# A decoder layer on one core: the order of the early loads and two scalings is changed

## The chip, the core and the metric

The program runs on one core of one Trainium2 chip. The metric is the device time of one execution in microseconds, here the median of three runs. The core has TensorE (PE, with its weight loads as PEld), VectorE (DVE), ScalarE (ACT), GpSimd (POOL) and SyncE (SP), each with its own instruction stream, and 16 DMA engines. Loads and stores are issued by SyncE, by ScalarE and, in the changed kernel, by GpSimd. Engines meet through semaphores.

## The reference

One decoder layer on 256 tokens of width 1024, in fp32:

```python
h = rms_norm(x, attn_norm)
qa, ka, va, qb, kb, vb = jnp.split(h @ w_in, SPLITS, axis=-1)   # 8 + 8 query heads, 2 + 2 kv heads of 64
# per-head rms norms of q and k, then
o_a = swa_attention(qa, ka, va, swa_sinks, rel_bias[:, :8])     # window 128, learned sinks
o_b = moba_attention(qb, kb, vb, rel_bias[:, 8:])               # one block of 256: causal
mix = concat(rms_norm(o_a, swa_out_norm), rms_norm(o_b, moba_out_norm))
x = x + mix @ w_out
hf = rms_norm(x, ffn_norm)
x = x + hier_moe(hf, ...)      # best of 4 groups, best 2 of its 8 experts, 32 experts of 1024 x 512 x 1024
gate = sigmoid(rms_norm(x, ple_norm) @ w_ple_gate)
x = x + gate * rms_norm(p @ w_ple_proj, ple_out_norm)
```

The scores of both head groups get a bias that depends on the distance of query and key through a table of 32 buckets (`rel_bias`).

## The kernel before

The 256 tokens are two blocks of 128, j = 0 and 1. The whole program is written out by hand for each engine, with waits on semaphores; nothing is scheduled by a planner. What an engine does next is the next line of its stream.

**First stage.** x and w_in (6.3 MB, eight chunks of 128 rows) are loaded by SyncE. TensorE transposes x, multiplies block 0 with w_in (`qkv(0, ...)`, L412), and uses block 1's multiplications (`qkv(1, ...)`, also L412) as filler between the small steps of block 0's attention. Norm gains are folded in later: a gain of a weight's input rows is multiplied into the weight matrix (w_out by L351, w_pg by L384, both on GpSimd), which takes the gains as columns `gT`, transposed from rows `gain_rows` on TensorE (`other_gains`, L427) and copied by DVE (L1000).

**The bias table.** TensorE multiplies the table with a one-hot of the bucket of each distance (`bias_by_distance`, L421), ScalarE copies the result to `v_head` (L795, semaphore `v_ready`), a DMA writes it to `bias_scratch` in HBM (`scr_out`), and another reads it back as `bias`, 16 heads of 256 entries for each of 128 partitions, each partition shifted by one (`bias_in`). DVE adds it to the scores in `softmax_max` (L1080).

**Block 0's attention.** ScalarE squares q and k (`squares`, L802), DVE sums them, GpSimd raises to -0.5 (`rsqrt_heads`, L331: first the k heads, then the q heads), DVE scales k (L1050, L1052), TensorE transposes q and k (L432), and computes scores (L456). Then for each of four head groups: DVE adds the bias and takes the maximum, ScalarE exponentiates, DVE makes the denominators (L1102), GpSimd divides (`probs_scaled`, L362), TensorE transposes the probabilities (L469) and multiplies them with v (L480). The output projection (L499) takes the scaled w_out.

**The queue of SyncE.** x, w_in, then a wait for `v_ready`, the scratch write, two quarters of w_out, the bias table, two quarters of w_out, and the first six of 12 ring slots with expert weights (1 MB each). A quarter of w_out goes to 64 partitions. The other six ring slots lie over w_in and wait for `qkv_mm`. Later come p, w_ple_proj and w_ple_gate (into `w_pg`, 4 MB).

**Routing and experts.** After the projections DVE chooses group and experts (`route`, L1188 to L1217) for block 0 and then block 1; its last operation is `member`. TensorE then ranks the tokens (L611, L613), DVE makes the selection matrix, TensorE gathers the tokens of an expert pair (`gather`, L626) and multiplies them with the pair's weights from the ring (L642 gate and up, L655 down). `n_ready` says that the number of rounds is known. In the loop over 16 pairs, SyncE reloads each ring slot (L284) as soon as TensorE has read it (`slots_read`): 12.6 MB a pair. The gate of the last step (L742) reads the scaled w_pg.

## Time and profile before

| | us |
|---|---|
| median of 3 runs | 690.32 |
| lowest and highest run | 690.26, 691.28 |
| span of the profiled execution | 689.3 |
| busy PE | 636.6 (92%) |
| busy DVE | 154.3 (22%) |
| busy ACT | 127.7 (19%) |
| busy POOL | 49.7 (7%) |

The profile is one execution. All start times below are counted from the span's start. Busy shares are means over the whole program; the stages have different limits, so the timeline and the table of stretches say more.
### The profile page before, as it was taken

What the parts mean: (1) busy time and instruction counts of PE and PEld (TensorE: products, weight loads), DVE (VectorE), ACT (ScalarE), POOL (GpSimd) and SP (SyncE); (2) the same over time, 40 slices, a digit from 0 to 9 for tenths busy, and PEclk for the clock granted to TensorE, in tenths of its full rate; (3) what the DMA queues carried; (4) which work ended last, traced back from release to release, by engine and by line L of the source; (5) the groups of instructions that cost most, each with busy time, mean ns of one, the idle gap of its engine ahead of it and who ended that gap; (6) DMA issues with size and microseconds to landing.
All of it is one profiled execution on the core that took longest, in us unless ns stands there. A gap on an engine that the chain in (4) does not pass through costs nothing.

```text
span 689.3 us, 7834 instructions
## 1 busy us (share of the span) xinstructions
PE 636.6 (92%) x2820; PEld 282.7 (41%) x2820; DVE 154.3 (22%) x335; ACT 127.7 (19%) x261; POOL 49.7 (7%) x50
## 2 busy tenths in 40 slices
PE   6983998979999999999999999999999989898897
PEld 3441554554343434343343434334342424242345
DVE  1051564470131120211112021111111120211122
ACT  0312444221401112010111202011111112010121
POOL 0044224340000000000000000000000000000000
PEclk9996999879999999999999999999999999999999
DMA  8799741708999999999999999999999999999501
GB/s 325 202 260 355 265 166 35 286 1 308 387 387 374 387 387 387 387 387 386 387 387 387 387 387 387 387 387 386 387 386 387 387 387 387 387 387 387 216 16 46
DMA packets 111148, 222.55 MB, mean 323 GB/s; under 512 B 6100, under 2 KB 8700, under 8 KB 111134
## 3 DMA queue, kind: packets, MB, share of 16 engines
q1 hardware_dynamic: 108442, 222.08, 88.8%
q10 hardware_dynamic: 2692, 0.29, 0.3%
q8 instruction: 8, 0.13, 0.1%
q14 instruction: 6, 0.05, 0.0%
HBM read 221.28 MB, written 1.07 MB: 323 GB/s over the span
## 4 chain that ended last, share of the span: by engine, by line
PE 63%; DMA 17%; SPq 9%; ACTq 3%; DVE 3%; issue 2%; ACT 2%; POOL 1%; POOLq 0%; DVEq 0%
PE bank L642 26%; DMA ring<-in_w_exp_gate 12%; PE bank L655 10%; PE bank L678 7%; SPq L284 7%; PE bank L626 6%; PE bank L742 4%; PE bank L499 4%; ACTq L765 3%; DMA wo_space<-in_w_out 3%; DMA ring<-in_w_exp_down 2%; SPq L264 2%; PE bank L412 1%; PE bank L456 1%; DVE wo_space L1286 1%
## 5 line engine op out<-in xcount | busy, mean ns | idle before, releaser
L642 PE MATMUL bank<-ring,wo_space 128*64 128x512 f32 x1024 | 233.0, 597 | 12.5 <-DMA ring<-in_w_exp_gate 8.0
L642 PEld LDWEIGHTS bank<-ring,wo_space 128*64 128x64 f32 x1024 | 71.5, 136 | 157.1 <-issue 155.1
L655 PE MATMUL bank<-ring,wo_space 128*64 128x512 f32 x512 | 113.6, 595 | 1.2 <-DMA ring<-in_w_exp_down 1.2
L1264 DVE TENSOR_TENSOR xs<-xs,bank 128x512 f32<-128x512 f32 x64 | 43.9, 687 | 179.9 <-PE bank L678 179.9
L678 PE MATMUL bank<-wo_space 128*128 128x512 f32 x128 | 67.4, 630 | 0.8 <-ACT wo_space L924 0.8
L626 PEld LDWEIGHTS bank<-wo_space,qh_space 128*128 128x128 f32 x512 | 62.7, 197 | 7.6 <-issue 7.5
L626 PE MATMUL bank<-wo_space,qh_space 128*128 128x128 f32 x512 | 64.4, 281 | 0.0
L655 PEld LDWEIGHTS bank<-ring,wo_space 128*64 128x64 f32 x512 | 35.4, 137 | 67.2 <-issue 65.4
L412 PE MATMUL bank<-ring,xo_space 128*128 128x512 f32 x96 | 44.4, 613 | 1.5 <-DMA ring<-in_w_in 1.5
L326 POOL TENSOR_TENSOR st<-st,neghalf 128x1 f32<-128x1 f32 (+1 forms) x7 | 4.3, 620 | 556.5 <-DVE st L1329 517.5
L1268 DVE COPY wo_space<-bank 128x512 f32<-128x512 f32 x16 | 11.1, 691 | 146.8 <-PE bank L655 146.8
L906 ACT COPY wo_space<-bank 128x512 f32<-128x512 f32 x32 | 18.8, 586 | 128.6 <-PE bank L626 128.6
L914 ACT ACTIVATE wo_space<-bank 128x512 f32<-128x512 f32 x16 | 9.6, 597 | 167.1 <-PE bank L642 167.1
L678 PEld LDWEIGHTS bank<-wo_space 128*128 128x128 f32 x128 | 20.4, 188 | 46.4 <-issue 45.5
L1286 DVE TENSOR_TENSOR wo_space<-wo_space,bank 128x512 f32<-128x512 f32 x16 | 11.0, 688 | 85.4 <-PE bank L642 85.4
L499 PE MATMUL bank<-wo_space,xo_space 128*128 128x512 f32 x64 | 29.0, 598 | 0.7 <-ACT xo_space L842 0.7
L742 PE MATMUL bank<-pg_space,ring 128*128 128x512 f32 (+1 forms) x80 | 27.9, 508 | 0.2 <-ACT ring L958 0.2
L412 PEld LDWEIGHTS bank<-ring,xo_space 128*128 128x128 f32 x96 | 18.2, 197 | 23.4 <-issue 21.4
L918 ACT COPY wo_space<-bank 128x512 f32<-128x512 f32 x16 | 9.4, 586 | 78.7 <-PE bank L664 78.7
L469 PE MATMUL bank<-ident,pg_space 128*128 128x128 f32 x48 | 7.3, 290 | 14.3 <-POOL pg_space L362 14.2
L742 PEld LDWEIGHTS bank<-pg_space,ring 128*128 128x128 f32 x80 | 15.1, 190 | 12.7 <-issue 11.5
L914 ACT ACT_TABLE_LOAD x15 | 19.2, 1283 | 0.7 <-issue 0.5
(163 smaller groups left out, 350.3 us busy)
## 6 DMA issues: line engine op xcount, KB each, us to landing
ring<-in_w_exp_gate SPq DMA_DIRECT2D x64, 1024.0 KB, 14.0
ring<-in_w_exp_up SPq DMA_DIRECT2D x64, 1024.0 KB, 14.2
ring<-in_w_exp_down SPq DMA_DIRECT2D x64, 1024.0 KB, 14.1
ring<-in_w_in SPq DMA_DIRECT2D x8, 768.0 KB, 13.8
wo_space<-in_w_out SPq DMA_DIRECT2D x4, 1024.0 KB, 14.7
pg_space<-in_w_ple_gate SPq DMA_DIRECT2D x1, 4096.0 KB, 13.2
pg_space<-bias_scratch SPq DMA_DIRECT2D x1, 2048.0 KB, 18.8
xs<-in_x SPq DMA_DIRECT2D x2, 512.0 KB, 4.0
```

The lines of the kernel that those rows point to most:

```text
L284: sp.dma_start(slot_of(s), expert_slot(pair, s)).then_inc(slot_in[s], 16)
L412: mm = pe.matmul(bank[:, 3 * j + n, :], xT[j][:, k, :], w_in_sb[:, k, n * 512:(n + 1) * 512], start=(k == 0), stop=(k == KD - 1))
L499: mm = pe.matmul(bank[:, PJ_BANKS[j][g][n], :], oT[j][:, g, i, :], w_out_sb[:, 4 * g + i, n * 512:(n + 1) * 512], start=(i == 0), stop=(i ...
L626: mm = pe.matmul(bank[:, b, (k % 4) * P:(k % 4 + 1) * P], h[:, j, k * P:(k + 1) * P], sel[:, j, :, :].rearrange("p e s -> p (e s)"), start ...
L642: mm = pe.matmul(bank[e * SLOTS:(e + 1) * SLOTS, 2 + part, :], xTe[:, 4 * half + k, e * SLOTS:(e + 1) * SLOTS], w[e][:, k, :], start=(half ...
L655: mm = pe.matmul(bank[e * SLOTS:(e + 1) * SLOTS, 6 + half, :], actT[:, m, e * SLOTS:(e + 1) * SLOTS], w[e][:, m, :], start=(m == 0), stop= ...
L678: pe.matmul(bank[:, 4 * j + n, :], swT[:, j * P:(j + 1) * P], y_sb[:, n * 512:(n + 1) * 512], start=True, stop=True).then_inc(mix_mm, 1)
L742: mm = pe.matmul(bank[:, b, 0:width], xfT[:, j, k, :], w_pg[:, k, c0:c0 + width], start=(k == 0), stop=(k == KD - 1))
L765: actv.dma_start(dst, src).then_inc(s, 16)
L906: actv.copy(xTe[:, 4 * b:4 * b + 4, :].rearrange("p k s -> p (k s)"), bank[:, b, :]).then_inc(xte_ready, 1)
L914: ACTF(silu, bank[:, 2, :], ACT.Silu).then_inc(silu_ready, 1)
L1264: V.tensor_tensor(xn, xn, bank[:, 4 * j + n, :], ALU.add).then_inc(mix_added, 1)
```

## The change

Four things are done.

1. SyncE issues w_out directly behind w_in, without waiting for `v_ready`; the scratch write and the bias table go to ScalarE's queue, which waits for `v_ready` and then for `scr_out`.
2. Five small loads (sinks, the two router weights, the two router biases) move from ScalarE to GpSimd, ahead of its first arithmetic.
3. GpSimd scales the first half of w_out ahead of the rsqrt of block 0 and the second half behind it; before, all of w_out came behind it. For this the gains are transposed sooner (`other_gains` after the third chunk of block 0, into bank 3), and the waits for `gT_ready` and `v_ready` move ahead of block 1's first matmul, which writes that bank.
4. GpSimd's scaling of w_pg also waits for `n_ready`.

```diff
@@ block.sync
-            sp.wait_ge(v_ready, 2)
-            sp.dma_start(scratch.ap().rearrange("(g h) m -> h g m", g=2), v_head).then_inc(scr_out, 16)
             for q in range(4):
-                if q == 2:
-                    sp.wait_ge(scr_out, 16)
-                    toeplitz = bass.AP(scratch, 0, [[1, P], [TOEP, 16], [1, 2 * P]])
-                    sp.dma_start(bias, toeplitz).then_inc(bias_in, 16)
                 g, u = q // 2, q % 2
                 sp.dma_start(w_out_sb[u * HD:(u + 1) * HD, 4 * g:4 * g + 4, :], wo[g, u]).then_inc(wout_in[q], 16)
@@ block.gpsimd
+            small(sinks[:, :], row("swa_sinks"), sinks_in)
...
+            small(r_bias[:, G:G + E], row("b_router_expert"), route_in)
...
+            def scale_w_out(g):
+                for u in range(2):
+                    pool.wait_ge(wout_in[2 * g + u], 16)
+                for k in range(4 * g, 4 * g + 4):
+                    pool.tensor_scalar(w_out_sb[:, k, :], w_out_sb[:, k, :], gT[:, 16 + k:17 + k], 1.0,
+                                       ALU.mult, ALU.mult).then_inc(wout_scaled, 1)
             rsqrt(1, st[:, 2:4], st[:, 2:4])
+            pool.wait_ge(gT_ready, 2)
+            scale_w_out(0)
             rsqrt_heads(2, 0, 8, 10)
             rsqrt_heads(3, 0, 0, 8)
-            pool.wait_ge(gT_ready, 2)
-            for k in range(KD):
...
+            scale_w_out(1)
...
             pool.wait_ge(wpg_in, 16)
+            pool.wait_ge(n_ready, 1)
@@ block.tensor
             bias_by_distance()
+            other_gains()
             qkv(0, range(3, KD))
-            other_gains()
             pe.wait_ge(xt_ready, 4)
+            pe.wait_ge(gT_ready, 2)
+            pe.wait_ge(v_ready, 2)
             qkv(1, range(2))
-            pe.wait_ge(gT_ready, 2)
@@ block.scalar
             for g in range(2):
                 actv.copy(v_head[:, g, :], bank[0:8, 6 + g, 0:TOEP]).then_inc(v_ready, 1)
+            actv.wait_ge(v_ready, 2)
+            actv.dma_start(scratch.ap().rearrange("(g h) m -> h g m", g=2), v_head).then_inc(scr_out, 16)
+            actv.wait_ge(scr_out, 16)
+            toeplitz = bass.AP(scratch, 0, [[1, P], [TOEP, 16], [1, 2 * P]])
+            actv.dma_start(bias, toeplitz).then_inc(bias_in, 16)
```

GpSimd between its constants and the first division of block 0's probabilities (`pg_space` is where these lie, `wo_space` is w_out, `f_h` the head factors), before:

```order
L321 MEMSET neghalf 128x24
L326 TENSOR_TENSOR st<-st,neghalf 128x2 [waits stat_v,pool_chain]
L331 TENSOR_TENSOR f_h<-ss_h,neghalf 128x2x2 [waits stat_v]
L331 TENSOR_TENSOR f_h<-ss_h,neghalf 128x2x8 [waits stat_v]
L351 TENSOR_SCALAR wo_space<-wo_space,gT 128x1024 [waits wout_in1,wout_in0,gT_ready]
L351 TENSOR_SCALAR wo_space<-wo_space,gT 128x1024 [waits wout_in1,wout_in0] x3
L351 TENSOR_SCALAR wo_space<-wo_space,gT 128x1024 [waits wout_in3,wout_in2] x4
L362 TENSOR_TENSOR pg_space<-pg_space,rden 128x512 [waits den_ready,exp_done] x4
```

All eight w_out scalings stand behind both rsqrt. In the changed kernel, on the same engine, from the end of its constants to the last scaling:

```order
L316 DMA sinks<-in_swa_sinks 128x8 [waits pool_chain]
L316 DMA w_r<-in_w_router_group 128x8x4
L316 DMA w_r<-in_w_router_expert 128x8x32
L316 DMA r_bias<-in_b_router_group 128x4
L316 DMA r_bias<-in_b_router_expert 128x32
L328 TENSOR_TENSOR st<-st,neghalf 128x2 [waits stat_v]
L349 TENSOR_SCALAR wo_space<-wo_space,gT 128x1024 [waits wout_in1,wout_in0,gT_ready]
L349 TENSOR_SCALAR wo_space<-wo_space,gT 128x1024 x3
L333 TENSOR_TENSOR f_h<-ss_h,neghalf 128x2x2 [waits stat_v]
L333 TENSOR_TENSOR f_h<-ss_h,neghalf 128x2x8 [waits stat_v]
L349 TENSOR_SCALAR wo_space<-wo_space,gT 128x1024 [waits wout_in3,wout_in2]
L349 TENSOR_SCALAR wo_space<-wo_space,gT 128x1024 x3
```

The five loads stand ahead of everything, and four of the eight w_out scalings stand ahead of the two rsqrt of block 0.

SyncE's queue from w_in on (`pg_space<-bias_scratch` is the bias table), before:

```order
L251 DMA ring<-in_w_in 128x1536 x8
L255 DMA bias_scratch<-qn_space 8x2x384 [waits v_ready]
L264 DMA wo_space<-in_w_out 64x4x1024 x2
L262 DMA pg_space<-bias_scratch 128x16x256 [waits scr_out]
L264 DMA wo_space<-in_w_out 64x4x1024 x2
L266 DMA ring<-in_w_exp_gate 128x4x512 x4
L266 DMA ring<-in_w_exp_up 128x4x512 x2
L267 DMA gB<-in_ffn_norm 128x1024
```

The scratch write's wait holds all that follows. In the changed kernel, the same queue:

```order
L251 DMA ring<-in_w_in 128x1536 x8
L256 DMA wo_space<-in_w_out 64x4x1024 x4
L258 DMA ring<-in_w_exp_gate 128x4x512 x4
L258 DMA ring<-in_w_exp_up 128x4x512 x2
L259 DMA gB<-in_ffn_norm 128x1024
L262 DMA ring<-in_w_exp_up 128x4x512 [waits qkv_mm]
```

The four quarters of w_out stand directly behind w_in, and the scratch write and the table are gone from this queue.

## Rows read from the trace of the kernel before

**Rows 1.** Chain that ended last, in order of time: start us, us, what
```profile
163.40 1.98 PE bank L626 x16
...
184.66 3.58 PE bank L642 x16
...
215.09 3.43 PE bank L642 x16
...
444.33 14.17 DMA ring<-in_w_exp_gate
...
509.38 14.17 DMA ring<-in_w_exp_gate
```

**Rows 2.** Stretches of time: length, busy us of each engine, granted clock, DMA share, GB/s
```profile
23.00:28.00 5.00, 5.00 (x13) 2.13 (x13) 0.17 (x1) 3.18 (x7) 0.72 (x1) 1.00 0.10 17
...
28.00:39.00 11.00, 11.00 (x35) 5.36 (x34) 4.88 (x14) 3.05 (x6) 3.23 (x2) 1.00 0.99 220
...
39.00:45.00 6.00, 6.00 (x41) 3.92 (x40) 1.83 (x4) 0.00 (x0) 5.09 (x5) 1.00 1.11 341
...
54.00:57.00 3.00, 0.00 (x0) 0.00 (x0) 0.00 (x0) 0.00 (x0) 0.14 (x1) 0.50 1.04 351
...
162.00:640.00 478.00, 458.72 (x2162) 188.51 (x2160) 76.31 (x128) 71.21 (x115) 0.00 (x0) 1.00 1.05 386
```

**Rows 3.** Timeline 35 to 67 us: start, us, engine, line, what, idle before
```profile
35.46 1.02 POOL L331 TENSOR_TENSOR f_h<-ss_h,neghalf 128x4 f32<-128x4 f32 x1 [9.00 <-DVE ss_h L1012]
...
36.79 2.90 POOL L331 TENSOR_TENSOR f_h<-ss_h,neghalf 128x16 f32<-128x16 f32 x1 [0.31 <-DVE ss_h L1012]
...
38.46 2.74 PE L412 MATMUL bank<-ring,xo_space 128*128 128x512 f32 x6
...
39.73 1.10 DVE L1044 TENSOR_SCALAR f_h<-f_h,st 128x16 f32<-128x16 f32 x1
...
43.88 5.42 PE L412 MATMUL bank<-ring,xo_space 128*128 128x512 f32 x12
...
46.94 1.12 DVE L1080 SCALAR_TENSOR_TENSOR pg_space<-bank,f_h,pg_space 128x128 f32<-128x128 f32 x4 [6.11 <-DMA pg_space<-bias_scratch]
...
51.85 0.18 DVE L1102 RECIPROCAL rden<-rsum 128x4 f32<-128x4 f32 x1
...
56.86 3.31 POOL L351 TENSOR_SCALAR wo_space<-wo_space,gT 128x1024 f32<-128x1024 f32 x3 [12.77 <-DMA wo_space<-in_w_out]
...
62.32 1.11 PE L469 MATMUL bank<-ident,pg_space 128*128 128x128 f32 x4 [13.02 <-POOL pg_space L362]
...
63.22 4.11 PE L412 MATMUL bank<-ring,xo_space 128*128 128x512 f32 x6
```

**Rows 4.** Timeline of the second routing, 136 to 153 us
```profile
136.65 8.78 POOL L384 TENSOR_SCALAR pg_space<-pg_space,gT 128x1024 f32<-128x1024 f32 x8
...
137.74 3.61 PE L586 MATMUL bank<-wo_space,v_space 128*128 128x512 f32 x4
...
145.74 0.63 PE L611 MATMUL bank<-member,before 128*128 128x32 f32 x2 [4.39 <-DVE member L1217]
...
147.15 5.80 PE L626 MATMUL bank<-wo_space,qh_space 128*128 128x128 f32 x32
```

**Rows 5.** Timeline 10 to 27 us, ScalarE and TensorE
```profile
10.18 10.88 ACTq L765 DMA_DIRECT2D r_bias<-in_b_router_group  x1
...
17.47 1.45 PE L421 MATMUL bank<-qh_space,tbl 33*8 33x384 f32 x4
...
25.42 0.84 ACT L795 COPY qn_space<-bank 8x384 f32<-8x384 f32 x2
```

**Rows 6.** DMA issues: KB each, median us from issue to landing
```profile
r_bias<-in_b_router_expert ACTq DMA_DIRECT2D x1, 16.0 KB, 4.0
```

**Rows 7.** Stretches of the two routings, DVE alone
```profile
116.00:119.50 3.50, 2.96 (x16) 1.00 0.11 8
...
136.70:145.70 9.00, 8.51 (x15) 0.69 0.00 0
```

More of the change, by code:

```diff
@@ L321, in _, with small @@
             link(pool.memset(neghalf[:, :], -0.5))
+            def small(dst, src, s):
+                pool.dma_start(dst, src).then_inc(s, 16)
+            row = lambda name: t[name].partition_broadcast(P).rearrange("q a c -> q (a c)")
+            small(sinks[:, :], row("swa_sinks"), sinks_in)
+            small(w_r[:, :, 0:G], t["w_router_group"][0].rearrange("(k p) g -> p k g", p=P), route_in)
+            small(w_r[:, :, G:G + E], t["w_router_expert"][0].rearrange("(k p) g -> p k g", p=P), route_in)
+            small(r_bias[:, 0:G], row("b_router_group"), route_in)
+            small(r_bias[:, G:G + E], row("b_router_expert"), route_in)
             def rsqrt(n, dst, src):
@@ L425, in other_gains @@
                 pe.wait_ge(gain_in, 16 * 8)
-                pe.wait_ge(v_ready, 2)
-                pe.transpose(bank[:, 7, 0:36], gain_rows[:, :], ident[0:36, 0:36]).then_inc(setup_mm, 1)
+                pe.transpose(bank[:, 3, 0:36], gain_rows[:, :], ident[0:36, 0:36]).then_inc(setup_mm, 1)
             def transposes(b, blocks):
@@ L768, in _ @@
             rows = lambda a: a.rearrange("(r c) -> r c", c=P)
-            row = lambda name: t[name].partition_broadcast(P).rearrange("q a c -> q (a c)")
             small(gain_rows[0:8, :], rows(t["attn_norm"][0]), attn_in)
@@ L999, in _ @@
             dve.wait_ge(setup_mm, 4)
-            V.tensor_copy(gT[:, 8:36], bank[:, 7, 8:36]).then_inc(gT_ready, 1)
+            V.tensor_copy(gT[:, 8:36], bank[:, 3, 8:36]).then_inc(gT_ready, 1)
             dve.wait_ge(gT_ready, 2)
```

9 lines of the change are left out of this document (removed).

## The prediction

> **What bounds the kernel now.** I read the chain of work that ended last first. In the middle of the expert loop a pair of experts costs TensorE 215.09 - 184.66 = 30.4 us. Late in the loop the chain runs through the weight loads: the same load comes back after 509.38 - 444.33 = 65.05 us for two pairs, 32.5 us a pair [rows 1]. So the weight stream is the slower of the two; TensorE starts with a full ring and catches up with it late. The stretches say the same: 386 GB/s from 162 to 640 us, one unbroken stream [rows 2], fed by the ring slots that TensorE releases from pair 0 on. Nothing in the loop changes, so the end moves by as much as pair 0 starts earlier or later. What matters is how soon TensorE reaches pair 0, which it does now at 147.15 + 5.80 = 153.0 us [rows 4].
>
> Two holes lie before that. After the scores of block 0, TensorE finishes its filler matmuls (43.88 + 5.42 = 49.3 us) and then waits 13.0 us for GpSimd, which can divide the probabilities (L362) only when all of w_out is scaled; that scaling sat 12.8 us on the w_out load and resumed at 56.86. DVE started the first softmax at 46.94, after 6.1 us on the bias table [rows 3]. Second, in the routing of block 1 TensorE waits 4.4 us for `member`, while GpSimd scales w_pg [rows 4].
>
> **The first stage.** Removed: SyncE no longer holds w_out behind `v_ready`. Between 23 and 28 us the DMA engines are idle (busy share 0.10), with w_in in place [rows 2]. w_out now follows w_in directly, at 23.0. Its first two quarters, 2.1 MB, need 2.1 / 0.220 = 9.5 us at the rate of the 28 to 39 stretch; alone they would land at 32.5.
>
> The bias table gets a queue of its own but no DMA engines of its own. TensorE's bias matmuls end at 17.47 + 1.45 = 18.9, and ScalarE's two copies (0.84 us) are done at 19.8, since its start is no longer held to 10.18 + 10.88 = 21.1 by an issue [rows 5]. The scratch write now meets a busy machine; the nearest row is a small ScalarE load that took 4.0 us [rows 6]. So the table is issued at about 19.8 + 0.4 + 4.0 = 24.2. Its 2.1 MB cost 2.1 / 0.341 = 6.2 us of the engines alone (39 to 45 stretch) [rows 2]. No row shows two large loads on two queues at once. I take an even split by time: the table lands at 24.2 + 12.4 = 36.6, and w_out's first half at 24.2 + 8.3 + 6.2 = 38.7. The second half follows in 9.5 us, at 48.2. The far ends are w_out first (32.5, rival 2) and the table last (rival 1).
>
> GpSimd's new order makes w_out gate the rsqrt of block 0. Four slices at 3.31 / 3 = 1.10 us take 4.4 us, to 43.1. The k rsqrt (1.02 us) ends at 44.1, instead of 36.5. About 0.9 us for DVE's three small operations behind it brings the k transposes at 45.0, and the filler that started at 38.46 [rows 3] starts at 45.3: 6.8 us late, with a new stall of some 6 us that the old order did not have. The q rsqrt (2.90 us) ends at 47.1, before scores (0,0) at about 48.8, so DVE is not late for it.
>
> Behind that everything shifts by 6.8: TensorE is ready for the first probability transposes at 49.3 + 6.8 = 56.1. DVE's first softmax operation to its first denominators took 52.03 - 46.94 = 5.1 us; 48.8 + 5.1 = 53.9, plus up to 2 us because a small DVE operation beside GpSimd's scaling takes longer (1.10 us at 39.73) [rows 3], plus 1.04 us for the division: 57.0 at most. The second half's scaling is over at 48.2 + 4.4 = 52.6. So nothing waits long.
>
> The clock: in the 13 us wait the granted clock fell to 0.50, the lower of its two levels, 1.2 GHz [rows 2], and the six matmuls behind it took 4.11 us against 2.74 [rows 3]; with the transposes that was about 1.9 us. My stall is half as long and may cost the same, of which 1.4 falls ahead of the transposes. TensorE gets there at 57.5 instead of 62.3, and at full clock: 4.8 + 1.9 = **6.7 us**.
>
> The other edits here cost nothing. `other_gains` is one 36-column transpose in either place. The v_ready and gT_ready waits ahead of block 1's matmuls are met by about 20. ScalarE waits on the scratch write until about 24 and has no work before 32; past 32 each microsecond would go to the squares and so to TensorE. Five small loads go to GpSimd, which is first missed after 32; their price is open (rival 3).
>
> **The routing.** GpSimd's eight scalings of w_pg (8.78 us from 136.65) now wait for `n_ready`. While they ran, 15 DVE operations were 8.51 us busy; the same list in the first routing is 2.96 us for 16 [rows 7]. So `member` would come some 5.5 us sooner, at 140.2 on the old time axis. TensorE is then the late one: its L586 product runs until 137.74 + 3.61 = 141.35. The gain is 145.74 - 141.35 = 4.4 us. The 32 gather matmuls took 5.80 us [rows 4] where a later 16 take 1.98 [rows 1], so up to 1.8 us more comes back if the clock stays up; I take 0.6. Together **5.0 us**, between 4.4 and 6.2.
>
> The scaling then runs from about 145 to 154 on the old axis. DVE does its key and weight copies there, each perhaps 1 us longer; the cover is pair 0's gathers and products on TensorE, until 163.4 [rows 1], and nobody reads w_pg before the last stage. Without that cover the copies would cost up to 6 us.
>
> A page says otherwise on the sharing. "DMA: Bandwidth & Descriptors" of the Trainium skill, SWDGE vs HWDGE vs iDMA, has each DMA engine go round its queues and switch at packet boundaries. By it a 1 KB row of the table would go for each 4 KB row of w_out; the result is rival 1. "SBUF — State Buffer" of the Trainium skill, Door 1, says that 64 partitions reach half the ports; w_out's quarters are such, and the trace agrees: 220 GB/s against 386.
>
> **The sum.** 6.7 + 5.0 = 11.7 us. The profiled execution spans 689.3, 1.0 under the median of 690.3, and that rest stays. 690.3 - 11.7 = 678.6.
>
> **Rivals.** (1) The table is starved. It is 128 rows of 1 KB on each of 16 DMA engines, 48 ns apiece (6.2 us / 128); w_out is 64 rows of 4 KB, 300 ns apiece (19 us / 64). One for one, w_out would be through near 46 and the table only at about 54.6, after 64 further turns beside expert rows. DVE starts there, and the transposes come 5.1 + 1.1 later, at 60.8: the stage gains 1.5 us, 6.5 in all, 683.8 us. For it: the row sizes. Against: nothing in this trace shows large loads sharing so. (2) w_out goes first, landing at 32.5, the table near 40. The k transposes are then hardly late, but the second half still lands at about 48.2, since the engines' time is the same, and GpSimd scales it ahead of the first division: 52.6 + 1.1 = 53.7. That gains 62.3 - 53.7 + about 1 us of clock = 9.6, in all 14.6, 675.7 us. Against: it needs the best order. (3) Slower: GpSimd is held by its five loads. ScalarE took from 7 to 21.7 for them, 10.88 us in one issue [rows 5]. Until T = 38 GpSimd would only wait for w_out anyway; behind that each microsecond costs one. The gain is gone at T = 50, three times ScalarE's price, and at T = 60 the kernel stands at 700. No row shows a GpSimd load, so it stays open. (4) The change does not do what it says for the end: something else feeds the stream, and pair 0 comes sooner for nothing. The unbroken 386 GB/s speaks against it.
>
> **How the numbers follow.** The forecast and its neighbours (676.5 to 681.5): 0.60. Rival 1 (681.5 to 685.5): 0.18. Rival 2 (below 676.5): 0.14. Rival 3: 0.05, of which 0.03 slower. Rival 4: 0.03, the old time. 673.5 to 685.5 holds the first three but for their edges. A measurement of this kernel can tell about 0.2%, 1.4 us. Faster 0.94, same 0.03, slower 0.03.
>
> **What would show it.** Right: TensorE waits near 39 to 45 us for DVE behind GpSimd's w_out scaling; the table lands before 42; the wait ahead of the first probability transposes is under 2 us; DVE's list in the second routing drops to about 3 us, and L586 ends after it; the stream still takes 32.5 us a pair and starts 11 to 12 us earlier. Wrong: DVE waits for the table past 48 (rival 1), GpSimd's loads end after 38 (rival 3), or the time from the stream's start to the end is another.

## The result and the profile after

| | us |
|---|---|
| kernel before, median (lowest to highest) | 691.46 (689.12 to 694.49) |
| changed kernel, median (lowest to highest) | 695.87 (691.68 to 698.31) |
| ratio, with 95% interval | 1.0053 (1.0038 to 1.0069) |
| span of the profiled execution, before and after | 689.3, 690.0 |

The changed kernel is slower, by 0.5% or 3.7 us. The forecast was 11.7 us faster, with 673.5 as the low and 685.5 as the high end: the sign is wrong and the range missed. The profiled execution is the fastest of the changed kernel's nineteen; how a slower one differs is shown with the repeated profile below. Ratios, and the median of e2 further down, leave out executions more than 1.5% above the fastest of their kernel.

The timeline of the first stage after the change, in the columns of [rows 3] (line numbers are the changed kernel's: L418 was L412, L437 was L432, L474 was L469, L349 was L351):

```profile
5.89 0.55 POOL L316 DMA_DIRECT2D r_bias<-in_b_router_expert  x1
...
9.62 2.81 PE L418 MATMUL bank<-ring,xo_space 128*128 128x512 f32 x6 [1.70 <-DMA ring<-in_w_in]
...
19.47 1.45 PE L427 MATMUL bank<-qh_space,tbl 33*8 33x384 f32 x4
...
21.02 0.84 ACT L795 COPY qn_space<-bank 8x384 f32<-8x384 f32 x2 [9.68 <-PE bank L427]
...
38.57 4.41 POOL L349 TENSOR_SCALAR wo_space<-wo_space,gT 128x1024 f32<-128x1024 f32 x4 [26.22 <-DMA wo_space<-in_w_out]
...
44.82 0.44 PE L437 MATMUL bank<-ident,qn_space 128*128 128x128 f32 x2 [4.62 <-DVE qn_space L1057]
...
50.19 4.41 POOL L349 TENSOR_SCALAR wo_space<-wo_space,gT 128x1024 f32<-128x1024 f32 x4 [3.34 <-DMA wo_space<-in_w_out]
...
62.93 1.13 DVE L1085 SCALAR_TENSOR_TENSOR pg_space<-bank,f_h,pg_space 128x128 f32<-128x128 f32 x4 [15.82 <-DMA pg_space<-bias_scratch]
...
69.27 1.12 PE L474 MATMUL bank<-ident,pg_space 128*128 128x128 f32 x4 [11.64 <-POOL pg_space L367]
```

The first half of w_out is in place at 38.6 (forecast 38.7), and TensorE waits for the k transposes until 44.8, behind GpSimd's scaling (forecast 45.0). But DVE, which started the softmax at 46.94 [rows 3], now waits 15.8 us on the bias table, until 62.9. The forecast had the table at 36.6. TensorE stands still for 11.6 us and starts the first probability transposes at 69.3: 7.0 us later than before instead of 4.8 sooner.

The chain that ended last, in the columns of [rows 1], says where those microseconds are:

```profile
21.89 8.72 DMA bias_scratch<-qn_space
...
30.63 32.22 DMA pg_space<-bias_scratch
...
148.13 5.23 PE bank L632 x32
...
153.36 10.45 PE bank L648 x48
...
445.19 14.05 DMA ring<-in_w_exp_gate
...
510.25 14.05 DMA ring<-in_w_exp_gate
```

The 24 KB scratch write takes 8.7 us and the table's load 32.2 us. Before, the table was issued at 28.10 and used at 46.94, 18.8 us later. Pair 0 starts at 153.4, against 153.0. From there nothing is new: the same load comes back after 510.25 - 445.19 = 65.06 us, as in [rows 1].

Stretches of time, in the columns of [rows 2]:

```profile
24.00:30.60 6.60, 6.60 (x17) 2.87 (x16) 0.00 (x0) 0.00 (x0) 0.00 (x0) 1.00 1.00 204
...
30.60:38.50 7.90, 7.90 (x20) 3.59 (x19) 2.97 (x6) 2.36 (x5) 0.00 (x0) 1.00 1.03 220
...
38.50:49.00 10.50, 5.88 (x18) 2.76 (x16) 3.32 (x9) 0.69 (x1) 8.28 (x6) 0.84 1.05 229
...
49.00:62.90 13.90, 8.63 (x46) 4.82 (x44) 0.00 (x0) 0.00 (x0) 4.41 (x4) 0.98 1.06 372
...
62.90:70.00 7.10, 0.73 (x4) 0.74 (x5) 5.12 (x20) 3.48 (x18) 1.11 (x2) 0.50 0.98 364
...
143.50:147.00 3.50, 1.36 (x5) 0.29 (x3) 2.93 (x15) 0.95 (x3) 0.00 (x0) 1.00 0.00 0
...
162.00:640.00 478.00, 458.41 (x2160) 188.34 (x2158) 76.36 (x128) 71.21 (x115) 0.00 (x0) 1.00 1.05 386
```

The engines' DMA share stays near 1.0 from 24 us on. While two queues hold large loads (30.6 to 49) they move 220 to 229 GB/s, little more than the 204 of w_out with only the small scratch write beside it (24 to 30.6). The early issue fills the hole of 23 to 28 us, as meant; the bytes that the table needs are behind others all the same. Between 49 and 62.9 the machine moves 372 GB/s, most of it expert weights that TensorE reads only 90 us later. The table is not the last to land: from 62.9 to 70 the engines still move 364 GB/s. The granted clock is 0.50 (1.2 GHz) behind the long wait and 0.98 in the stretch before it.

The second routing, against [rows 4]:

```profile
142.82 1.98 PE L592 MATMUL bank<-wo_space,v_space 128*128 128x512 f32 x4
...
146.71 0.19 DVE L1222 TENSOR_TENSOR member<-ra 128x32 f32<-128x32 f32 x1
...
146.95 0.41 PE L617 MATMUL bank<-member,before 128*128 128x32 f32 x2 [2.14 <-DVE member L1222]
...
151.27 9.17 POOL L390 TENSOR_SCALAR pg_space<-pg_space,gT 128x1024 f32<-128x1024 f32 x8 [7.81 <-DVE n_i L1257]
```

GpSimd scales w_pg only from 151.3, and DVE's 15 operations from 143.5 to 147 are busy 2.93 us against 8.51 [rows 7]. TensorE waits 2.1 us for `member` instead of 4.4. From the start of the product (L592, was L586) to the ranking it is 146.95 - 142.82 = 4.1 us against 145.74 - 137.74 = 8.0: 3.9 us are gained there and 0.6 in the gathers (5.23 against 5.80), so that part of the change works.

### The profile page after: what moved, and what is told of

It reads as the page before. It is cut to its first block, busy times and chain, and to the rows that moved or that the text cites. A ratio compares the mean times of both kernels' runs of the same rounds, so it can differ in the third digit from the quotient of the medians.

```text
span 690.0 us, 7827 instructions
## 1 busy us (share of the span) xinstructions
PE 634.2 (92%) x2820; PEld 281.1 (41%) x2820; DVE 151.1 (22%) x335; ACT 127.7 (19%) x261; POOL 53.8 (8%) x55
## 4 chain that ended last, share of the span: by engine, by line
PE 64%; DMA 23%; SPq 7%; DVE 3%; issue 2%; ACT 1%; POOL 0%; DVEq 0%; ACTq 0%; POOLq 0%
PE bank L648 26%; DMA ring<-in_w_exp_gate 12%; PE bank L661 10%; PE bank L684 7%; SPq L276 7%; PE bank L632 5%; DMA pg_space<-bias_scratch 5%; PE bank L748 4%; PE bank L504 4%; DMA ring<-in_w_exp_down 2%; DMA ring<-in_w_in 2%; PE bank L418 2%; DMA bias_scratch<-qn_space 1%; PE bank L461 1%; DVE wo_space L1291 1%
## 5 line engine op out<-in xcount | busy, mean ns | idle before, releaser
L1269 DVE TENSOR_TENSOR xs<-xs,bank 128x512 f32<-128x512 f32 x64 | 43.9, 687 | 180.0 <-PE bank L684 180.0
L661 PEld LDWEIGHTS bank<-ring,wo_space 128*64 128x64 f32 x512 | 35.5, 137 | 67.1 <-issue 65.3
L418 PE MATMUL bank<-ring,xo_space 128*128 128x512 f32 x96 | 46.2, 631 | 3.1 <-DMA ring<-in_w_in 3.1
L911 ACT COPY wo_space<-bank 128x512 f32<-128x512 f32 x32 | 18.8, 586 | 127.0 <-PE bank L632 127.0
L684 PEld LDWEIGHTS bank<-wo_space 128*128 128x128 f32 x128 | 20.4, 188 | 46.4 <-issue 45.5
L504 PE MATMUL bank<-wo_space,xo_space 128*128 128x512 f32 x64 | 29.0, 598 | 0.7 <-ACT xo_space L847 0.7
L418 PEld LDWEIGHTS bank<-ring,xo_space 128*128 128x128 f32 x96 | 18.6, 202 | 26.5 <-issue 21.3
L828 ACT ACTIVATE pg_space<-pg_space,negm 128x128 f32<-128x128 f32 (+1 forms) x32 | 14.2, 444 | 37.2 <-DVE negm L1094 37.2
L748 PEld LDWEIGHTS bank<-pg_space,ring 128*128 128x128 f32 x80 | 15.1, 190 | 12.7 <-issue 11.5
## 6 DMA issues: line engine op xcount, KB each, us to landing
pg_space<-bias_scratch ACTq DMA_DIRECT2D x1, 2048.0 KB, 32.2
```

Source lines behind the costliest of these rows:

```text
L418: mm = pe.matmul(bank[:, 3 * j + n, :], xT[j][:, k, :], w_in_sb[:, k, n * 512:(n + 1) * 512], start=(k == 0), stop=(k == KD - 1))
L504: mm = pe.matmul(bank[:, PJ_BANKS[j][g][n], :], oT[j][:, g, i, :], w_out_sb[:, 4 * g + i, n * 512:(n + 1) * 512], start=(i == 0), stop=(i ...
L661: mm = pe.matmul(bank[e * SLOTS:(e + 1) * SLOTS, 6 + half, :], actT[:, m, e * SLOTS:(e + 1) * SLOTS], w[e][:, m, :], start=(m == 0), stop= ...
L684: pe.matmul(bank[:, 4 * j + n, :], swT[:, j * P:(j + 1) * P], y_sb[:, n * 512:(n + 1) * 512], start=True, stop=True).then_inc(mix_mm, 1)
L748: mm = pe.matmul(bank[:, b, 0:width], xfT[:, j, k, :], w_pg[:, k, c0:c0 + width], start=(k == 0), stop=(k == KD - 1))
L911: actv.copy(xTe[:, 4 * b:4 * b + 4, :].rearrange("p k s -> p (k s)"), bank[:, b, :]).then_inc(xte_ready, 1)
```

## The experiments

All ratios are against executions of the kernel before taken in the same session, with 95% intervals, so they need not be the quotient of two medians of this table. Where no ratio stands, there is one execution. "Table" is when DVE starts to use it, "transposes" when TensorE starts the first ones of the probabilities; both are from one profiled execution of each kernel.

| kernel | ratio | us | table | transposes |
|---|---|---|---|---|
| before | 1 | 691.5 | 46.9 | 62.3 |
| changed | 1.0053 (1.0038 to 1.0069) | 695.9 | 62.9 | 69.3 |
| e1 routing edit alone | 0.9925 (0.9900 to 0.9950) | 686.5 | 43.9 | 60.3 |
| e5 all but the routing edit | 1.0095 (1.0059 to 1.0131) | 700.3 | 62.5 | 68.8 |
| e11 table alone on the DMA engines | one execution | 689.2 | 33.5 landed | 65.3 |
| e2 table in SyncE's queue | 0.9887 (0.9861 to 0.9914) | 685.0 | by 52.6 | 64.9 |
| e3 expert loads held | 0.9905 (0.9883 to 0.9928) | 684.9 | 54.0 | 60.4 |
| e10 small loads on ScalarE | 1.0170 (1.0133 to 1.0207) | 703.4 | 69.7 | 76.0 |
| e4 table in half rows | one execution | 703.3 | 75.1 | 81.5 |
| e9 w_out in half rows | one execution | 691.9 | 60.7 | 67.0 |
| e8 e3, both rsqrt first | 0.9911 (0.9877 to 0.9945) | 687.0 | 56.3 | 62.7 |
| b1 w_out in small pieces | 0.9901 (0.9875 to 0.9928) | 685.8 | 43.9 | 59.3 |
| b2 table first in SyncE's queue | 0.9862 (0.9810 to 0.9914) | 682.5 | by 44.3 | 58.5 |
| b3 b2, second scaling late | 0.9735 (0.9710 to 0.9761) | 676.1 | by 44.3 | 52.3 |
| b4 e1, second scaling late | 0.9802 (0.9775 to 0.9830) | 678.8 | 45.5 | 51.8 |
| b5 b3, small loads on ScalarE | 0.9762 (0.9726 to 0.9798) | 676.6 | by 43.8 | 52.7 |
| r1 changed kernel again | one execution | 696.8 | 65.1 | 71.4 |

**The two parts by themselves.** e1 is the kernel before with the routing edit alone:

```diff
             pool.wait_ge(wpg_in, 16)
+            pool.wait_ge(n_ready, 1)
```

> The kernel before with one edit: GpSimd's scaling of w_pg also waits for n_ready. The trace of the changed kernel shows member after DVE's list of 3.2 us instead of 9.0 us and pair 0 at 153.3 although the first stage was 6.8 us late. Theory (routing edit gains, queue edit loses): 5.5 to 6.5 us faster than before, pair 0 at 146.5, ratio 0.991 to 0.992. Rival (the routing gain belongs to the late first stage, which gave DVE other company): under 3 us faster, ratio above 0.996.

e5 is the changed kernel without that line:

```diff
             pool.wait_ge(wpg_in, 16)
-            pool.wait_ge(n_ready, 1)
```

> The changed kernel without GpSimd's wait for n_ready, the other half of the decomposition. If the parts add, it loses what the route edit alone brought (5.2 us): 9 us slower than before, 699 to 703 us, ratio 1.011 to 1.015, and DVE's list in the second routing is 8 to 9 us again. If the late first stage hides the lock (the w_pg load and its scaling fall elsewhere), it stays within 2 us of the changed kernel.

The routing edit alone is worth 0.75%, 5.2 us (forecast 5.0 in the prediction and 5.5 to 6.5 for this run). In e1 the product ahead of the ranking takes 3.78 us and `member` is there when it ends:

```profile
138.44 3.78 PE L587 MATMUL bank<-wo_space,v_space 128*128 128x512 f32 x4
...
142.01 0.47 PE L612 MATMUL bank<-member,before 128*128 128x32 f32 x2
```

All the rest of the change costs 0.95%, 6.6 us, where 6.7 had been forecast as a gain (the run itself was expected at 1.011 to 1.015). Their sum, 1.4, and the 3.7 measured for both agree within the intervals. In e5 GpSimd scales w_pg beside DVE's list again and TensorE waits for `member` as before:

```profile
155.71 0.64 PE L616 MATMUL bank<-member,before 128*128 128x32 f32 x2 [4.37 <-DVE member L1221]
```

So the failure is in the first stage alone.

**Is it the other queue, or what lies in it beside?** e11 keeps the table in ScalarE's queue but SyncE holds w_out until it has landed:

```diff
+            sp.wait_ge(bias_in, 16)
             wo = t["w_out"][0].rearrange("(g u i d) n -> g u d i n", g=2, u=2, i=4)
```

> The changed kernel, with SyncE holding w_out and all behind it until bias_in: the table is alone on the DMA engines, still in ScalarE's queue. Theory (sharing is the cause): the scratch write takes 2 to 4 us and the table lands 7 to 9 us after its issue, at 32 to 36. Rival (ScalarE's queue is slow by itself, or the load is slow when ScalarE issues it): 15 us or more after its issue. w_out then lands some 11 and 20 us after the table, the first probability transposes come at 57 to 62, kernel 682 to 687 us.

```profile
25.50 0.41 ACTq L801 DMA_DIRECT2D pg_space<-bias_scratch  x1
...
33.49 2.81 SPq L257 DMA_DIRECT2D wo_space<-in_w_out  x4
```

The scratch write takes 3.6 us instead of 8.7 and the table 8.0 instead of 32.2. ScalarE's queue is not slow; 24.2 us of the table's time and 5.1 of the write's are what w_out and the expert weights take from it. The kernel takes 689.2 us, more than the 682 to 687 expected: w_out now comes late in its turn (first half at 46.2), and the transposes at 65.3.

e3 holds only the expert loads, so the table meets w_out but nothing behind it:

```diff
                 sp.dma_start(w_out_sb[u * HD:(u + 1) * HD, 4 * g:4 * g + 4, :], wo[g, u]).then_inc(wout_in[q], 16)
+            sp.wait_ge(bias_in, 16)
             for s in range(RING // 2):
```

> The changed kernel, with SyncE holding the expert loads until bias_in, so that the table shares the DMA engines only with w_out. Theory A (one row of the table for one row of the other queue): after w_out's end near 49 us the table has the engines alone and lands at 49 + at most 4 = 53 us; DVE starts some 10 us sooner than at 62.9; kernel 683 to 687 us. Theory B (the table got nearly all it needed beside w_out and the expert loads are no cause, the delay lies in its own rows): it lands at 60 us or later, the kernel within 2 us of the changed one.

```profile
31.54 0.40 ACTq L801 DMA_DIRECT2D pg_space<-bias_scratch  x1
...
50.34 4.41 POOL L350 TENSOR_SCALAR wo_space<-wo_space,gT 128x1024 f32<-128x1024 f32 x4 [2.62 <-DMA wo_space<-in_w_out]
...
54.03 1.13 DVE L1086 SCALAR_TENSOR_TENSOR pg_space<-bank,f_h,pg_space 128x128 f32<-128x128 f32 x4 [6.04 <-DMA pg_space<-bias_scratch]
```

The table now lands at 54.0, 8.9 us sooner, and the kernel is 1.5% faster than the changed one. It is not faster than e1 beyond the intervals, so the moves of the loads still gain nothing here. One row for one row (theory A) put the table at 53 at the latest, near the 54.0 measured.

e2 takes the table back into SyncE's queue, between the second and third quarter of w_out, and leaves the scratch write with ScalarE:

```diff
             for q in range(4):
+                if q == 2:
+                    sp.wait_ge(scr_out, 16)
+                    toeplitz = bass.AP(scratch, 0, [[1, P], [TOEP, 16], [1, 2 * P]])
+                    sp.dma_start(bias, toeplitz).then_inc(bias_in, 16)
...
-            actv.wait_ge(scr_out, 16)
-            toeplitz = bass.AP(scratch, 0, [[1, P], [TOEP, 16], [1, 2 * P]])
-            actv.dma_start(bias, toeplitz).then_inc(bias_in, 16)
```

> The changed kernel, with the bias table's load back in SyncE's queue between the second and third quarter of w_out (SyncE waits there for scr_out; the scratch write stays with ScalarE). Theory (the table was starved in a queue of its own): the table lands at 32.5 + 6.2 = 38.7 to 41 us instead of 62.9, DVE no longer waits for it, the first probability transposes come at 53 to 57 us, and the kernel takes 674 to 680 us. Rival (the table is late because the DMA engines have too much ahead of it in any order, w_out's first half included): it lands past 48, and the kernel takes more than 684 us.

```profile
pg_space<-bias_scratch SPq DMA_DIRECT2D x1, 2048.0 KB, 18.0
```

```profile
52.62 1.12 DVE L1086 SCALAR_TENSOR_TENSOR pg_space<-bank,f_h,pg_space 128x128 f32<-128x128 f32 x4 [3.73 <-PE bank L465]
...
59.42 4.40 POOL L353 TENSOR_SCALAR wo_space<-wo_space,gT 128x1024 f32<-128x1024 f32 x4 [10.80 <-DMA wo_space<-in_w_out]
...
64.88 1.11 PE L478 MATMUL bank<-ident,pg_space 128*128 128x128 f32 x4 [5.39 <-POOL pg_space L371]
```

By ratio this is 1.7% faster than the changed kernel, but it takes 685.0 us, and the table, issued at 31.4 and 18.0 us under way, lands at 49.4. The expected 38.7 to 41 and 674 to 680 us were missed; both numbers are on the rival's side (past 48, more than 684): too much is ahead of the table in this order as well. DVE no longer waits for the table but for TensorE's scores (52.6). The transposes start at 64.9, still far from the 57.5 of the prediction, for two reasons. The scratch write shares with w_out and takes 9.2 us, so the second half of w_out is issued only at 31.9 and lands at 59.4. And the loads of one queue overlap: in my forecast for this run the first half landed when its bytes were through; it landed at 40.4.

**What sets the share?** Rival 1 of the prediction had each DMA engine take one row from either queue in turn. e4 halves the table's rows to 512 B (two loads), e9 halves w_out's to 2 KB (eight loads):

```diff
-            toeplitz = bass.AP(scratch, 0, [[1, P], [TOEP, 16], [1, 2 * P]])
-            actv.dma_start(bias, toeplitz).then_inc(bias_in, 16)
+            for c in range(2):
+                half = bass.AP(scratch, c * P, [[1, P], [TOEP, 16], [1, P]])
+                actv.dma_start(bias[:, :, c * P:(c + 1) * P], half).then_inc(bias_in, 16)
```

> The changed kernel, with the table loaded as two halves of 512 B rows instead of one load of 1 KB rows: the same bytes in twice as many rows. If each turn between the queues takes one row, the table needs 256 turns instead of 128 and lands much later, past 75 us, and the kernel is 10 us or more slower than the changed one. If the queues share by bytes or by time, it lands near 63 to 66 us as now.

```diff
+                for c in range(2):
+                    n = slice(512 * c, 512 * c + 512)
+                    sp.dma_start(w_out_sb[u * HD:(u + 1) * HD, 4 * g:4 * g + 4, n], wo[g, u, :, :, n]).then_inc(wout_in[q], 16)
```

> The changed kernel, with w_out loaded in rows of 2 KB instead of 4 KB (eight loads of 512 KB; same bytes, same targets), the table's rows untouched. If the two queues take turns by rows, the table gets twice as many turns beside w_out: it lands at 51 to 56 us instead of 62.9 (latency 20 to 25 us instead of 32), and w_out's second half later than 50.2. If they share by bytes or by time, the table's latency stays at 30 to 34 us.

```profile
30.96 17.43 ACTq L801 DMA_DIRECT2D pg_space<-bias_scratch  x2
...
75.14 1.13 DVE L1086 SCALAR_TENSOR_TENSOR pg_space<-bank,f_h,pg_space 128x128 f32<-128x128 f32 x4 [17.85 <-DMA pg_space<-bias_scratch]
```

```profile
29.09 0.41 ACTq L802 DMA_DIRECT2D pg_space<-bias_scratch  x1
...
60.65 1.13 DVE L1087 SCALAR_TENSOR_TENSOR pg_space<-bank,f_h,pg_space 128x128 f32<-128x128 f32 x4 [13.34 <-DMA pg_space<-bias_scratch]
```

By the times alone e9 speaks against turns by the row: they promised the table in 20 to 25 us, and it took 31.5 instead of 32.2. e4 came out where they put it (75.1 us), but its two issues held ScalarE for 17.4 us, which delayed the second of them, the squares and all behind them. The packets decide. The trace keeps the queue of each DMA packet, q1 for SyncE's and q10 for ScalarE's, and a row is a packet: the table has 2,048 rows, and in e11 ScalarE's queue moves 2,064 packets from the table's issue to its landing. The lines below hold queue, packets, MB and the share of the engines. First the changed kernel, from the issue of the table to the landing of w_out's first half (30.6 to 38.5 us):

```profile
q1 hardware_dynamic: 430, 1.66, 97.2%
q10 hardware_dynamic: 81, 0.08, 5.4%
```

From there to the end of w_out (38.5 to 50.2 us):

```profile
q1 hardware_dynamic: 703, 2.08, 77.4%
q10 hardware_dynamic: 701, 0.72, 27.7%
```

The same stretch of e9, between its two halves of w_out (38.8 to 52.8 us):

```profile
q1 hardware_dynamic: 1095, 2.13, 70.9%
q10 hardware_dynamic: 1095, 1.12, 37.7%
```

So two things hold. The table's first row moves late: none by 36.5 us, 5.9 us after the issue, and 15 by 37; in e11, alone, 73 rows have moved 1.5 us after the issue. From then on the engines do take turns by the row, one for one, also in e4 with rows of 512 B (902 and 903 packets from 48.5 to 56 us) and in e10 beside expert rows (496 and 498 from 54 to 58). In the changed kernel they go on so beside the expert rows, with 1215 and 1211 packets from 50.2 to 60; only its last rows come thinner. By bytes the table gets 0.72 of 2.80 MB beside w_out and 1.30 of 4.77 MB (27%) from 50.2 to 62.9. The small scratch write shows the same late start: issued at 21.9, its first packet moves behind 27. e9's forecast left out the late start and had the whole table beside w_out; 680 of its rows were still to come when w_out was through at 52.8. What keeps the first row back is not shown.

**The small loads.** e10 is the changed kernel with the five loads back on ScalarE, after its gain rows:

```diff
@@ block.gpsimd
-            small(sinks[:, :], row("swa_sinks"), sinks_in)
...
@@ block.scalar
             small(gain_rows[28:36, :], rows(t["ffn_norm"][0]), gain_in)
+            small(sinks[:, :], row("swa_sinks"), sinks_in)
...
```

> The changed kernel with the five small loads back on ScalarE, behind its eleven others. In six profiles with these loads on GpSimd TensorE waited some 3.1 us on w_in in three places, in those with them on ScalarE 1.5 to 1.9 us in one. Theory (GpSimd's loads slow w_in): w_in waits fall to under 2 us and block 0's products end 1.5 to 2.5 us sooner; but ScalarE is held to 20 to 22 us again, the scratch write goes out at 23 to 25, so the table lands as late or later, 62 to 68 us, kernel 0 to 4 us slower than the changed one. Rival (the scratch write's start does not matter): 1 to 2 us faster.

```profile
9.88 15.35 ACTq L762 DMA_DIRECT2D r_bias<-in_b_router_group  x1
...
32.39 0.31 ACTq L794 DMA_DIRECT2D bias_scratch<-qn_space  x1
...
49.83 0.39 ACTq L797 DMA_DIRECT2D pg_space<-bias_scratch  x1
...
69.66 1.13 DVE L1082 SCALAR_TENSOR_TENSOR pg_space<-bank,f_h,pg_space 128x128 f32<-128x128 f32 x4 [10.54 <-DMA pg_space<-bias_scratch]
```

1.2% slower than the changed kernel, 8 us, where 0 to 4 were expected. With w_out issued behind w_in, ScalarE is held 15.4 us in one issue; its copies come 10.5 us later, and the scratch write, which it waits for before it can square q and k, takes 17.4 us. The table's load is issued only at 49.8 and takes another 19.7 us. So the second edit earns its place beside the first.

Whether it costs something is less clear. With the five loads on GpSimd TensorE waits 1.2 to 3.5 us on w_in, in one to three places, in eleven traces, and without them at most 1.9, in one place or none, in six. But these waits are not what counts: in e10, with one of 1.3 us, the matmuls themselves take longer (18 in 10.0 us, in 8.0 in the kernel before). The bias matmuls start at 19.0 to 20.2 in the eleven and at 16.9, 17.5, 18.6, 19.1, 19.3 and 19.3 in the six, and b4's 19.3 and b1's 18.6 come from kernels that do the same as the kernel before up to there. So most of the step from 17.47 [rows 5] to 19.47 can be scatter. e10 starts them at 19.3, only 0.2 us sooner than the changed kernel, where its theory expected block 0's products 1.5 to 2.5 us sooner.

**The k stall.** e8 is e3 with both rsqrt ahead of all scalings.

```diff
             pool.wait_ge(gT_ready, 2)
-            scale_w_out(0)
             rsqrt_heads(2, 0, 8, 10)
             rsqrt_heads(3, 0, 0, 8)
+            scale_w_out(0)
             scale_w_out(1)
```

> The kernel with the expert loads held until bias_in, and with both rsqrt of block 0 ahead of both w_out scalings on GpSimd. That kernel waited 5.1 us at the k transposes behind the first scaling, but DVE got the table only at 54.0. Theory (the table sets the stage, the new stall of 5 us is covered by it): the wait at the k transposes is under 1 us, the first probability transposes still come at 59 to 60.5, and the time is within 1.5 us of the held kernel. Rival (the stall is on the path): 4 to 5 us faster than the held kernel.

The stall at the k transposes is gone and the time is that of e3 within the intervals: the late table covers it. In the profiled execution the table came later than in e3 (56.3 against 54.0) and the transposes with it (62.7, expected 59 to 60.5). What the stall costs where the table is early was not tried by itself.

**Versions that could beat both.** b1 is e1 with each half of w_out in eight loads of 256 KB that alternate between the two halves of the partitions.

```diff
+            def half(g):
+                for i in range(4):
+                    for u in range(2):
+                        sp.dma_start(w_out_sb[u * HD:(u + 1) * HD, 4 * g + i, :], wo[g, u, :, i, :]).then_inc(wout_in[2 * g], 16)
```

> The kernel before with two edits: n_ready wait, and each half of w_out loaded in eight pieces of 256 KB that alternate between partitions 0 to 63 and 64 to 127, instead of two pieces of 1 MB. Theory (a load to 64 partitions runs at 210 to 220 GB/s because of its target, so two targets in flight at once run at up to 386): w_out's second half lands near 46 to 49 us instead of 56.9, the first probability transposes come at 51 to 54 instead of 62.3, kernel 674 to 679 us. Rival (the pieces keep the rate): it is as fast as with the route edit alone, 685 to 687 us.

Nothing came of it: 202 and 228 GB/s at 26 to 31 and 31 to 36 us against 197 and 212 in e1, and w_out's second half is scaled from 53.8 instead of 54.8, where 46 to 49 was expected.

b2 puts the table first, as e11 does too, but in one queue. The table stays in SyncE's queue, directly behind w_in and ahead of all of w_out; ScalarE writes the scratch, GpSimd has the small loads, and both rsqrt come first. The edit of b2 against b1, beside the moves that it shares with the changed kernel:

```diff
-            half(0)
             sp.wait_ge(scr_out, 16)
             toeplitz = bass.AP(scratch, 0, [[1, P], [TOEP, 16], [1, 2 * P]])
             sp.dma_start(bias, toeplitz).then_inc(bias_in, 16)
+            half(0)
             half(1)
```

> The changed kernel with SyncE's order w_in, wait for scr_out, bias table, w_out in the alternating pieces, expert loads, and both rsqrt ahead of the scalings; the scratch write and the five small loads stay where the change put them. Theory (order in one queue decides): the scratch write at 21.7 lands by 25 us since nothing is queued behind w_in, the table by 33, w_out at 45 with the pieces at full rate and at 53 without; first probability transposes at 50 to 52 or at 58 to 59; kernel 670 to 675 or 679 to 683 us.

b3 moves the second scaling of w_out behind the last division, since the output projection is the first to read it:

```diff
             scale_w_out(0)
-            scale_w_out(1)
...
             probs_scaled(0, 3)
+            scale_w_out(1)
             rsqrt_heads(4, 1, 8, 10)
```

> The table-first kernel (its time was 0.986 of before, first probability transposes at 58.5, held by GpSimd's scaling of w_out's second half, landed 53.0) with that scaling moved behind the division of block 0's last head group; it is read only by the second projection of block 0, 20 us later. Theory (nothing else holds the first division): first probability transposes at 50 to 51.5 us, wait under 1 us, clock kept up, kernel 8 to 10 us under the table-first one, 672 to 675 us, ratio 0.971 to 0.976. Rival (the next w_out or filler dependency takes over): under 4 us gained.

```profile
43.76 4.41 POOL L354 TENSOR_SCALAR wo_space<-wo_space,gT 128x1024 f32<-128x1024 f32 x4 [1.78 <-DMA wo_space<-in_w_out]
...
44.33 1.13 DVE L1087 SCALAR_TENSOR_TENSOR pg_space<-bank,f_h,pg_space 128x128 f32<-128x128 f32 x4 [2.08 <-PE bank L466]
...
52.28 0.65 PE L479 MATMUL bank<-ident,pg_space 128*128 128x128 f32 x4 [1.08 <-POOL pg_space L371]
```

In b3 the table is there before DVE has its scores (44.3), GpSimd scales only half of w_out ahead of the divisions (43.8), the first transposes start at 52.3, 10 us sooner than before, with hardly a wait ahead of them, and the kernel takes 0.9735 of the time of before: 18 us less, and 3.2% less than the changed kernel. b2 alone gave 1.4%, still held by GpSimd at the second scaling (58.5). It moves the table, the pieces of w_out and the two rsqrt at once; their shares were not measured apart.

b4 is e1 with only that late scaling; neither queue nor issuer differs from before:

```diff
+            scale_w_out(0)
...
             probs_scaled(0, 3)
+            scale_w_out(1)
             rsqrt_heads(4, 1, 8, 10)
```

> The kernel before with two edits only: n_ready wait, and GpSimd's scaling of w_out's second half behind the division of block 0's last head group. The table lands near 44 to 47 in SyncE's old order, so the first probability transposes come at 50.5 to 53.5 instead of 60 to 62 and the kernel is 6 to 9 us faster than with the route edit alone: 676 to 681 us, ratio 0.977 to 0.984. Rival: under 3 us gained over the route edit.

```profile
45.49 1.13 DVE L1085 SCALAR_TENSOR_TENSOR pg_space<-bank,f_h,pg_space 128x128 f32<-128x128 f32 x4 [2.88 <-DMA pg_space<-bias_scratch]
```

Two small edits, 2.0%. The step from e1 to b4 is 1.2%, that from b4 to b3, all the moves of loads together, 0.7%. b5 is b3 with the small loads on ScalarE, behind the scratch write:

```diff
             actv.dma_start(scratch.ap().rearrange("(g h) m -> h g m", g=2), v_head).then_inc(scr_out, 16)
+            small(sinks[:, :], row("swa_sinks"), sinks_in)
+            small(r_bias[:, 0:G], row("b_router_group"), route_in)
...
```

> The fastest kernel so far (table first, scaling of w_out's second half late, 0.9735 of before) with its five small loads on ScalarE behind the scratch write, the two router weights last, instead of on GpSimd ahead of everything. If GpSimd's early loads slow w_in, block 0's products end 1.5 to 2.5 us sooner, the table is out as early as now, and it is 1 to 3 us faster, ratio 0.969 to 0.973. If w_in's waits have another cause, it is as fast, and slower if ScalarE is held past 32 us by its own queue.

It equals b3 within the intervals, so the 1 to 3 us expected are not there. The waits on w_in are shorter, but the bias matmuls start only 0.5 us sooner; the scratch write takes 1.6 us, and nothing of that reaches the end.

**The changed kernel once more**, for its scatter.

> The changed kernel itself, a second profile beside the first. If the late table is its property and no accident of one execution: scratch write to landing 8 to 10 us, table landing at 60 to 66 us, first probability transposes at 67 to 72.

```profile
71.41 0.71 PEld L474 LDWEIGHTS bank<-ident,pg_space 128*128 128x128 f32 x4 [11.52 <-POOL pg_space L367]
...
124.23 6.46 PE L504 MATMUL bank<-wo_space,xo_space 128*128 128x512 f32 x8
...
150.19 3.73 PE L592 MATMUL bank<-wo_space,v_space 128*128 128x512 f32 x4
```

```profile
120.00:130.00 10.00, 8.99 (x31) 5.72 (x32) 3.62 (x19) 1.77 (x4) 4.93 (x4) 0.66 0.01 2
```

The table is again 32.8 us under way and the transposes start at 71.4, 2.1 us later than in the first profile. From there to the product ahead of the ranking it takes 78.8 us against 73.6: the granted clock is 0.66 from 120 to 130 us, where the first profile has 1.00, and one group of the output projection (L504) takes 6.46 us against 3.68. The product itself takes 3.73 us against 1.98, but here `member` is there when it ends, and from the product to pair 0 it is 2.1 us less. Pair 0 starts at 158.6, and these three differences are the 5.1 us between spans of 690.0 and 695.1. What makes the clock fall in one execution and not in the other is not shown.

## Why the prediction was wrong

**The step that failed is the table's.** "So the table is issued at about 19.8 + 0.4 + 4.0 = 24.2", and by "an even split by time" it "lands at 24.2 + 12.4 = 36.6". Measured were 30.6 and 62.9. Of the 26.3 us between forecast and result, 8.72 - 4.0 = 4.7 are the scratch write, 21.9 - 20.2 = 1.7 the later start of it, and 32.2 - 12.4 = 19.8 the load. The write's price came from a load issued at 21.09, just before the engines ran dry [rows 2, 5, 6]; e11 (3.6 us) and the changed kernel (8.7) show that what stands in the queue beside it decides. For the load no row of before had two large loads on two queues, the text said so, and still took an even split by time. The engines took turns by the row, and a row of the table is a quarter of a row of w_out, behind a start of some 6 us in which it moved nothing. The sign hung on this step: with the table at 62.9 the transposes come at 69.3, and the routing's 5 us do not make up for it.

**Rival 1** had the mechanism, turns by the row, and the starved table with it, at a chance of 0.18. It gave the load 54.6 - 24.2 = 30.4 us, and 32.2 were measured; that these are so near is luck in part, since it had no late start of the first row. It missed by the scratch write and its later start: with the issue at 30.6 its 30.4 us end at 61.0, the transposes come at 67.2, and nothing is left of a gain in the first stage. So its 683.8 us was still too low. Its rule is the one that the prediction took from "DMA: Bandwidth & Descriptors" of the Trainium skill, SWDGE vs HWDGE vs iDMA, and the trace agrees, with 703 packets of one queue and 701 of the other. "DMA: Bandwidth & Descriptors" of the Trainium skill, Issuing engines are not separate DMA queues, says that loads from several engines run on the same 16 DMA engines and that issuing from another engine saves only sequencer time. The runs agree: 204 GB/s with w_out in one queue, 220 to 229 with the table in a second, and 8.0 us against 32.2 for the same load. Rival 2, w_out first, holds only for its first half.

**Rival 3**, the one on the slower side, is false: GpSimd's five issues take 3.7 us and end at 6.4. The kernel became slower by another road, to which the text gave no chance at all, since its starved table cost at most 5.2 us of the gain.

**The k stall** was right in mechanism, and its times are near: transposes at 44.8 (45.0), a wait of 4.6 us (some 6), first half landed at 38.6 (38.7). The 38.6 is luck in part. The forecast had 9.5 us for this half and 6.2 for a table beside it from 24.2 on; the table came at 30.6, and in e11, where nothing was in the other queue, the half alone took 12.7 us (33.5 to 46.2). e8 shows that the stall cost nothing in the end, because the table was later still.

**The second half of w_out** was forecast at 48.2 and scaled from 50.2. That GpSimd must scale it ahead of the first division I took as given, as the kernel before has it. b4 shows that this order, not the loads, makes most of the 13.0 us wait of before: moving it alone brought the transposes from 60.3 (e1) to 51.8 and the ratio from 0.9925 to 0.9802, with no load moved at all.

**The routing** was right: 5.0 forecast, 5.2 by e1. Its sub-step, that the product ends after `member`, holds in e1 and in the repeated profile, where the product takes 3.78 and 3.73 us. It fails in the first profile of the changed kernel, where the product took 1.98 us at full clock and `member` came 2.1 us behind it. The cover of the w_pg scaling held; DVE's copies beside it end before pair 0 needs them.

**The small loads** were put at no cost. With them back on ScalarE the bias matmuls start 0.2 us (e10) and 0.5 us (b5 against b3) sooner, and the kernel is no faster. The 17.47 of [rows 5], from which the forecast counted the copies, is an early value: e1, b1 and b4, which do the same up to there, have 16.9, 18.6 and 19.3.

**The end** moves with pair 0, as said: 690.0 - 153.4 = 536.6 us from its first gate product to the end, against 689.3 - 153.0 = 536.3, and 695.1 - 158.6 = 536.5 in the repeated profile. So rival 4, that something else feeds the end, is out.

## What to carry to other kernels

Here a load on the critical path gained nothing from a queue of its own while another queue held megabytes: put such a load ahead of them in the same queue, or hold back what is not needed yet. Before moving transfers, ask whether the engine that waits is held by the transfer or by the order of its own list; here one scaling behind the division gave more (1.2%) than all moves of loads together (0.7%). Where two queues share, count the rows of each and not the bytes: here each got one row in turn, so the load with the smaller rows was starved. Where no row of the trace shows how two things share, give the unfavourable rule a price for every step ahead of it too, and the chance that it deserves.

## What the runs showed of the hardware that I had not expected

- A 2.1 MB load takes 8.0 us alone, 18.0 between quarters of w_out in one queue (e2), 22.4 and 25.1 beside w_out only (e3, e8), 19.7 when issued behind w_out's end beside expert loads (e10), and 32.2 beside both. The 24 KB write takes 1.6 to 4.3 us where SyncE has nothing queued behind w_in, 7.6 to 9.6 where w_out follows directly, and 17.4 in e10.
- Two queues with large loads moved one row each in turn, whatever the size of the rows: 703 and 701 packets (4 KB and then 2 KB against 1 KB), 1095 and 1095 (e9, 2 KB against 1 KB), 902 and 903 (e4, 2 KB against 512 B).
- The first row of a load in the second queue moves some 6 us behind its issue where w_out is queued in the first (30.6 to behind 36.5 us), some 4 beside expert rows (e10: none by 53.5, 42 by 54, issue at 49.8), and within 1.5 alone (e11).
- An issue can hold the engine that makes it: 15.4 us for one small load (e10), 17.4 for two loads of 1 MB (e4), with the machine busy.
- Of consecutive loads in one queue the first is not finished when its bytes would be through: in e11 12.6 x 0.195 = 2.5 MB moved between 33.5 us and the landing of the first 2.1 MB of w_out, with nothing in the other queue.
- The same 18 matmuls of block 0 took 10.0 us in e10 and 8.0 in the kernel before: the first ones follow each other every 0.86 us instead of 0.43, at a granted clock of 1.00 in both traces. The cause is not shown.
- Loads to alternating halves of the partitions moved hardly more than one half after the other (b1: 202 and 228 GB/s against 197 and 212).
